# Own tokens feature-major, modulation blocks in pairs and identity products ahead of the loop

**Trace summary.** One profiled execution on the slowest core, in us unless ns is written; L12 is line 12 of the kernel. 1 busy time (PEld: TensorE's weight loads), 2 busy tenths in 40 slices (PEclk: granted clock), 3 DMA queues, 4 the chain that ended last, 5 costly groups with the idle time before them and its releaser, 6 DMA issues.

```text
span 392.9 us, 6046 instructions; the slowest of 8 cores (389.5 to 392.9 us)
## 1 busy us (share of the span) xinstructions
PE 366.6 (93%) x2230; PEld 298.5 (76%) x2230; DVE 211.0 (54%) x465; ACT 178.7 (45%) x368; POOL 88.9 (23%) x84
## 2 busy tenths in 40 slices
PE   0769999999999999999999999999989889999995
PEld 0646767888888888888888888877877778788884
DVE  2352242685676614679324875163698777511654
ACT  3563353763545403625435622434678676501400
POOL 2200000333222011043350620016363645000000
PEclk9889999999999999999999999999999999999999
DMA  6988636158877443863639255042558674500332
GB/s 190 322 270 289 227 150 214 58 184 176 189 131 168 122 148 89 301 202 101 220 101 278 82 147 160 27 128 69 155 147 233 170 236 131 204 12 2 108 111 105
DMA packets 40642, 62.41 MB, mean 159 GB/s; under 512 B 17604, under 2 KB 22212, under 8 KB 39588
## 3 DMA queue, kind: packets, MB, share of 16 engines
q1 hardware_dynamic: 40612, 62.02, 53.2%
HBM read 57.29 MB, written 7.01 MB: 164 GB/s over the span
## 4 chain that ended last, share of the span: by engine, by line
PE 85%; DVE 6%; issue 3%; DMA 3%; ACT 1%; POOL 0%; SPq 0%; DVEq 0%
PE banks L315 23%; PE banks L316 22%; PE banks L317 22%; PE banks L780 4%; PE banks L793 3%; PE banks L815 3%; DMA x_third<-x_rows 3%; PE banks L632 2%; DVE w_a L1171 2%; PE banks L605 2%; DVE scores L1451 1%; PE banks L756 1%; PE banks L582 1%; PE banks L642 1%; DVE act_lo L1473 1%
## 5 line engine op out<-in xcount | busy, mean ns | idle before, releaser
L315 PE MATMUL banks<-w_a,act_hi 128*128 128x512 f32 x160 | 64.2, 401 | 1.7 <-DVE w_b L1171 1.7
L316 PE MATMUL banks<-w_a,act_hi 128*128 128x512 f32 x160 | 63.0, 394 | 0.0
L317 PE MATMUL banks<-w_a,act_lo 128*128 128x512 f32 x160 | 62.9, 393 | 0.0
L907 ACT ACTIVATE w_a<-w_raw 128x512 fp32r<-128x512 f32 x64 | 38.3, 626 | 32.9 <-DMA w_raw<-weights 23.3
L1171 DVE TENSOR_TENSOR w_a<-w_raw,w_a 128x512 fp32r<-128x512 f32 x56 | 40.7, 748 | 20.7 <-ACT w_a L907 20.7
L553 POOL TENSOR_TENSOR bias<-mask,bias 128x440 f32<-128x440 f32 x32 | 37.4, 1176 | 28.9 <-DMA bias<-bias_tables 28.9
L315 PE MATMUL banks<-act_hi,w_a 128*128 128x512 f32 x96 | 38.2, 398 | 0.0
L317 PE MATMUL banks<-act_hi,w_a 128*128 128x512 f32 x96 | 37.5, 390 | 0.0
L316 PE MATMUL banks<-act_lo,w_a 128*128 128x512 f32 x96 | 37.4, 390 | 0.0
L315 PEld LDWEIGHTS banks<-w_a,act_hi 128*128 128x128 f32 x160 | 30.4, 190 | 8.0 <-DVE w_b L1171 1.8
L520 POOL TENSOR_TENSOR h_rstd<-h_meansq,minus_half 128x8 f32<-128x8 f32 x14 | 23.9, 1709 | 53.0 <-DVE h_meansq L1221 53.0
(11 more groups left out here) (134 smaller groups left out, 663.2 us busy)
## 6 DMA issues: line engine op xcount, KB each, us to landing
w_raw<-weights SPq DMA_DIRECT2D x72, 256.0 KB, 4.1
w_mod<-w_mod SPq DMA_DIRECT2D x8, 1024.0 KB, 8.0
bias<-bias_tables SPq DMA_DIRECT2D x32, 220.0 KB, 3.6
x_t<-x_rows SPq DMA_DIRECT2D x8, 512.0 KB, 5.7
w_gate<-w_gate SPq DMA_DIRECT2D x8, 512.0 KB, 6.2
x_cols<-x_columns SPq DMA_DIRECT2D x6, 512.0 KB, 8.2
v_win<-v_rows SPq DMA_DIRECT2D x12, 240.0 KB, 4.4
v_rows<-v_sb SPq DMA_DIRECT2D x32, 80.0 KB
```

The source lines that it names most:

```text
L315: nc.tensor.matmul(bank, left[0], right[0], start=first, stop=False)
L316: nc.tensor.matmul(bank, left[0], right[1], start=False, stop=False)
L317: return nc.tensor.matmul(bank, left[1], right[0], start=False, stop=last)
L907: nc.scalar.activation(w_slot(n)[:, 0, :], raw[n % RAW][:], ACT.Copy).then_inc(w_hi, 1)
```

**Timings so far.**

| What | Before |
|---|---|
| time, median of 3 runs | 394.66 us (392.6 to 395.98) |
| the profiled execution's own time | 394.8 us |
| its span, slowest core | 392.9 us (cores 389.5 to 392.9) |
| PE busy | 366.6 us, 93% |
| DVE, ACT, POOL busy | 211.0, 178.7, 88.9 us |
| chain that ended last | PE 85%, DVE 6%, issue 3%, DMA 3%, ACT 1% |
| moved by DMA | 62.41 MB, mean 159 GB/s |
| 5 to 10 us: PE busy, DMA | 0.00 us, 304 GB/s |
| 20 to 25 us: PE busy, DMA | 3.00 us, 345 GB/s |
| 30 to 60 us: PE busy | 30.00 us |

**Computes.**

```python
def rms_norm(x, g):
    y = x * rsqrt(mean(x * x, axis=-1, keepdims=True) + EPS)
    return y * g

shift, scale, gate = split(silu(cond) @ w_ada + b_ada, 3)     # for c and for c_ctx
h  = rms_norm(x, norm_g) * (1 + scale) + shift                 # x: (4096, 1024)
hc = rms_norm(ctx, norm_g) * (1 + cscale) + cshift             # ctx: (256, 1024)
a_u, a_v, a_g, q, k, v, b_g = split(h @ w_in, 7)               # 7 x 512 columns
ck, cv = split(hc @ w_in[:, KV], 2)
out_a = gelu(a_u) * (w_s mixed over rms_norm(gelu(a_v))) * silu(a_g)
out_b = attention(rms_norm(q), rms_norm(k), v, ck, cv, bias) * silu(b_g)
out = x + gate * (concat(out_a, out_b) @ w_out)
```

**Change tried.** The four own tiles now come from a new input `x_first`, which the host lays out with features on partitions, in four loads of two feature blocks each, into `x_T`. ScalarE squares each block, VectorE adds the squares over the blocks, and four products with a column of ones sum over the partitions. One GpSimd operation makes all four roots; four transposes spread them over partitions, and VectorE multiplies x with them block by block. VectorE makes h and its low part, ScalarE computes the rounded part straight from `x_T`. The modulation blocks are summed in the groups (0), (1), (2, 3), (4, 5), (6, 7), all but the first between the products. TensorE does 36 identity products before the sums and 8 before the loop, into a PSUM bank that is overwritten later. The weight loads come earlier in the queue than before against the modulation loads, and the wait for the weights is now one for each of `w_a` and `w_b`.

```diff
 B_MOD, QUADS = 4, 4
-B_X = ((7, 1), (0, 5), (2, 3), (6, 1))
+B_SUMS, B_FIRST = (0, 1, 2, 3), 3
 B_RSTD = 4
+WARM_UP, WARM_ON = 36, 8
 B_TURN = (1, 2, 3)
 FIRST_K, FIRST_V = (7, 5, 0, 1), (6, 2, 3)
 COL_BANKS, TOK_BANKS = (0, 1, 2, 3), (4, 5, 6, 7)
...
 HALF = KT // 2
+GROUPED = ((0,), (1,), (2, 3), (4, 5), (6, 7))
+SUM_AT = {0: 1, 1: 1, 3: 0, 5: 0}
 STEPS = [[(k, c) for c in range(4)] for k in range(HALF)] + [[(k, c) for k in range(HALF, KT)] for c in range(4)]
 QUERY_TURNS = {0: (0, 1), 1: (2,), 3: (3,)}
...
         return w_split, n + 1 - (len(POOL_SPLITS) if n >= POOL_SPLITS.stop else 0)
-    mod_places = banks[:, B_MOD, 2 * P:2 * P + 2], banks[:, B_MOD, 2 * P + 2:2 * P + 4]
+    def group_of(j):
+        return next(i for i, group in enumerate(GROUPED) if j in group)
+
+    def mod_places(j):
+
+        at = 4 * GROUPED[group_of(j)].index(j)
+        return banks[:, B_MOD, at:at + 2], banks[:, B_MOD, at + 2:at + 4]
...
+            for i in range(2):
+                load_first(i)
             sp.dma_start(cols[:], cols_d).then_inc(cols_in, 16)
-            for t in range(FIRST):
-                load_x(t)
+            for i in range(2, KT // 2):
+                load_first(i)
             load_mod(0)
+            for n in range(2):
+                load_w(n)
             load_mod(1)
-            for j in range(KT):
-                load_w(2 * j)
-                load_w(2 * j + 1)
-                if j + 2 < KT:
-                    load_mod(j + 2)
+            for n in range(2, 4):
+                load_w(n)
+            load_mod(2)
+            for j in range(3, KT):
+                load_mod(j)
+                load_w(2 * j - 2)
+                load_w(2 * j - 1)
+            for n in range(2 * KT - 2, 2 * KT):
+                load_w(n)
...
-            for t in range(FIRST):
-                root_x(t)
+            pool.wait_ge(first_meaned, 1)
+            nc.gpsimd.tensor_tensor(x_rstd[:, 0:FIRST], x_meansq[:, 0:FIRST], minus_half[:, 0:FIRST], ALU.pow
+                                    ).then_inc(first_rooted, 1)
...
             pe.wait_ge(ident_ready, 1)
+            pe.wait_ge(ones_ready, 1)
+
+            def warm(count):
+                for _ in range(count):
+                    nc.tensor.matmul(banks[:, FIRST_K[0], 0:P], ident[:], ident[:], start=True, stop=True)
+
+            warm(WARM_UP)
+            pe.wait_ge(first_added, KT - 1)
             for t in range(FIRST):
-                for half in range(2):
-                    turn_x(t, half)
-
-            def sum_mods(j):
-
-                if j == 0:
+                last = nc.tensor.matmul(banks[:, B_SUMS[t], 0:2], squares_T[:, 0, t * P:(t + 1) * P], ones[:],
+                                        start=True, stop=True)
+            last.then_inc(first_summed, 1)
+
+            def sum_mods(i):
+
+                group = GROUPED[i]
+                if i == 0:
                     pe.wait_ge(cond_made, 1)
                 else:
-                    pe.wait_ge(cols_made, j)
-                pe.wait_ge(wmod_in[j % 3], 16 * (j // 3 + 1))
+                    pe.wait_ge(cols_made, group[0])
+                for j in group:
+                    pe.wait_ge(wmod_in[j % 3], 16 * (j // 3 + 1))
+                places = sorted(j % 3 for j in group)
+                slots = slice(places[0], places[-1] + 1, max(places[-1] - places[0], 1))
                 for k in range(KT):
                     rows = slice(k % QUADS * (P // QUADS), (k % QUADS + 1) * (P // QUADS))
-                    last = nc.tensor.matmul(banks[rows, B_MOD, 0:2 * P], cond_st[:, k, :], w_mod[j % 3][:, k, :],
-                                            start=(k < QUADS), stop=(k >= KT - QUADS))
+                    last = nc.tensor.matmul(banks[rows, B_MOD, 0:2 * P * len(group)], cond_st[:, k, :],
+                                            w_mod[:, slots, k, :], start=(k < QUADS), stop=(k >= KT - QUADS))
                 last.then_inc(mods_summed, 1)
-            def turn_mods(j):
-
-                if j == 0:
+            def turn_mods(i):
+
+                if i == 0:
                     pe.wait_ge(pick_made, 1)
-                pe.wait_ge(mods_taken, j + 1)
-                for s in range(2):
-                    last = nc.tensor.matmul(mod_places[s], mod_part[j % 2][:, s * P:(s + 1) * P], pick[:],
-                                            start=True, stop=True)
+                pe.wait_ge(mods_taken, i + 1)
+                places = sorted(j % 3 for j in GROUPED[i])
+                for j in GROUPED[i]:
+                    for s in range(2):
+                        at = (2 * places.index(j % 3) + s) * P
+                        last = nc.tensor.matmul(mod_places(j)[s], mod_part[i % 2][:, at:at + P], pick[:],
+                                                start=True, stop=True)
                 last.then_inc(mods_turned, 1)
-            for j in range(2):
-                sum_mods(j)
-                turn_mods(j)
+            sum_mods(0)
+            pe.wait_ge(first_rooted, 1)
+            for t in range(FIRST):
+                last = nc.tensor.transpose(banks[:, B_FIRST, t * P:(t + 1) * P],
+                                           x_rstd[:, t:t + 1].to_broadcast([P, P]), ident[:])
+            last.then_inc(first_spread, 1)
+            turn_mods(0)
+            warm(WARM_ON)
             for j in range(KT):
-                pe.wait_ge(w_split, 2 * j + 2)
                 pe.wait_ge(h_split, j + 1)
                 for weights, first_banks, done in ((w_a, FIRST_K, k_done), (w_b, FIRST_V, v_done)):
+                    pe.wait_ge(w_split, 2 * j + 1 + int(weights is w_b))
                     for t, bank in enumerate(first_banks):
+                        if weights is w_a and j in SUM_AT:
+                            if t == SUM_AT[j]:
+                                sum_mods(group_of(j + 1))
+                            if t == SUM_AT[j] + 2:
+                                turn_mods(group_of(j + 1))
                         last = tile_product(t, bank, weights, j)
...
-                if t >= 2:
-                    act.wait_ge(x_squared, x_square_count(t) - 1)
+                if t > FIRST:
+                    act.wait_ge(x_squared, t - FIRST)
                 nc.scalar.activation(junk[:], x_place(t)[:], ACT.Square, accum_out=x_sumsq[:, t:t + 1]
                                      ).then_inc(x_squared, 1)
-
-            def norm_x(t):
-                act.wait_ge(x_rooted, t + 1)
-                nc.scalar.activation(normed_place(t)[:], x_place(t)[:], ACT.Copy, scale=x_rstd[:, t:t + 1]
-                                     ).then_inc(x_normed, 1)
             def take_mods(j):
                 act.wait_ge(mods_summed, j + 1)
                 if j >= 2:
                     act.wait_ge(mods_turned, j - 1)
-                nc.scalar.activation(mod_part[j % 2][:], banks[:, B_MOD, 0:2 * P], ACT.Copy).then_inc(mods_taken, 1)
+                part = slice(0, 2 * P * len(GROUPED[j]))
+                nc.scalar.activation(mod_part[j % 2][:, part], banks[:, B_MOD, part], ACT.Copy).then_inc(mods_taken, 1)
             def tanh_cond():
...
-            def take_x(t, half):
-                act.wait_ge(x_turned, 2 * t + half + 1)
-                nc.scalar.activation(xn_T[:, 4 * half:4 * half + 4, t * P:(t + 1) * P],
-                                     banks[:, B_X[t][half]].rearrange("p (k c) -> p k c", k=4), ACT.Copy
-                                     ).then_inc(x_taken_act, 1)
-
-            def make_first_h(j):
-
+            def square_first(j):
+                act.wait_ge(x_first_in[j // 2], 16)
+                nc.scalar.activation(squares_T[:, j], x_T[:, j], ACT.Square).then_inc(first_squared, 1)
+
+            def take_first():
+                nc.scalar.activation(rstd_bc[:], banks[:, B_FIRST], ACT.Copy).then_inc(first_taken, 1)
+
+            def round_first_h(j):
+
+                act.wait_ge(x_scaled, j + 1)
                 act.wait_ge(cols_made, j + 1)
-                if j == 0:
-                    for half in range(2):
-                        act.wait_ge(*taken(FIRST - 1, half))
-                if j >= 2:
-                    act.wait_ge(h_split, j - 1)
-                nc.scalar.activation(hf[j % 2][:, 0:FIRST * P], xn_T[:, j, :], ACT.Identity, scale=a_col[:, 0, j:j + 1],
-                                     bias=b_col[:, 0, j:j + 1]).then_inc(h_made, 1)
-                act.wait_ge(h_made, j + 1)
-                nc.scalar.activation(act_hi[:, j, 0:FIRST * P], hf[j % 2][:, 0:FIRST * P], ACT.Copy
-                                     ).then_inc(h_rounded, 1)
+                nc.scalar.activation(act_hi[:, j, 0:FIRST * P], x_T[:, j], ACT.Identity, scale=a_col[:, 0, j:j + 1],
...
+            for j in range(HALF):
+                square_first(j)
             tanh_cond()
-            square_x(0)
-            norm_x(0)
-            square_x(2)
-            norm_x(2)
-            take_x(0, 0)
-            norm_x(3)
-            take_x(0, 1)
```

(151 more changed lines are left out.)

16 lines of the change are left out of this document (4 added, 12 removed).

**Estimate beforehand.** The prediction took the kernel, where the change acts, to be bound by the path to its first real product; 5.7 (start) + 1.3 (clock) - 0.3 (loop) = 6.7 us off 394.7 gave 388.0 us, range 385.2 to 392.0.

**Outcome.** Change in run time: -1.3%.

The changed kernel takes 389.95 us (median of four executions; 389.13 to 390.44 without the one named below) against 395.25 us for the kernel before; the ratio is 0.9866, with a 95% interval of 0.9817 to 0.9915. That is 5.3 us less. The profiled execution took 389.13 us.

The account below looks back on a forecast made before the run.

Parts of the forecast that it names:

- That the start saves and the rest passes it on: After the first product: TensorE hardly waits, 4.4 us on the score side at longest, so the start's saving reaches the end.
- That the first product comes 5.7 us earlier: Path to the first product: without per-tile norm, x transposes and second modulation block, low part done at 20.9, 5.7 us saved.
- That identity products give back 1 to 1.5 us of clock: Where products begin, 3.41 us of work at clock 0.67: identity products ahead return 1 to 1.5 us, summed as 1.3.
- That one more block in the loop and the pairs are nearly even: In the loop: seven modulation blocks instead of six cost 1.6 us, summing in pairs gives back about 1.3.
- The way to a slower end, VectorE or the loads falling behind in the loop: Loop: eight steps each stretched 1.2 us lose 9.6 us, ending at 397.6 us; chance 0.06 for slower by over 1%.

**Why the prediction was right, and which term was mis-sized.**

The prediction was 388.0 us, with 385.2 to 392.0 as range; the kernel took 389.95, so the direction and the main mechanism, an earlier start that reaches the end, held, and the gain was 5.3 in place of 6.7 us.

The main cause of the measured 5.3 us is that the first real product starts 3.79 us earlier on the mean of the eight cores (25.40 to 21.61 us). In addition the loop runs 1.22 us shorter from there to the first transposes of normed keys behind it, called the turn (56.03 to 54.81). Their sum, 5.01 us, reaches the end nearly unchanged, and the spans are 5.49 us shorter on the mean (391.26 to 385.77). The last half microsecond is not explained: TensorE's waits on the score side differ by core and run, from 1.5 to 4.7 us.

- *That the start saves and the rest passes it on*: right. From the turn on, the next 105 us take 104.77 to 104.88 us in every kernel.
- *That the first product comes 5.7 us earlier*: this is the step that was off; it came 3.79 earlier on the mean, and 3.71 on the slowest cores (26.59 to 22.88). The steps behind the last square were priced too short, the sums and the root above all. On the slowest core the forecast had 1.5 us from the last added square to the root, and it took 2.4 (15.30 to 17.70), as the four small sums took 1.05 and the root 1.01 us. The spread was forecast to be done at 17.6 and was at 18.97, the low part of h at 20.9 and was at 22.2. Then came 0.7 us in which the 8 identity products, at half clock on this core and three others, still held the queue. The clock has a part in it as well: with enough identity products at the start to keep it on all cores, the work from sum to low part took 6.27 in place of 7.11 us.
- *Where these 3.79 us come from*: the prediction gave all of it to the norm, the transposes and a modulation block that leave the path. 2.03 us are the earlier low part of h (23.28 to 21.25), with the feature-major layout and its one sum; up to half a microsecond of it can be the landing of x, since the last square was added between 13.49 and 14.09 us from run to run. The layout was not run by itself. 1.76 us are the shorter gap from low part to product (2.12 to 0.36), because the first key weights are split ahead and each weight block is waited for by itself, and the 8 identity products keep 0.30 us of that gap. That order alone, put into the kernel before, took 393.16 us, 2.1 less than before; taken out of the changed kernel, it left 390.74 us, 3.7 less than before, with a gap of 1.59 us. So the order is some 30 to 40% of the gain in time.
- *What the early split costs*: the prediction had it nowhere. VectorE does it between the spread of the roots and the scaling of x, which starts 0.65 us behind the spread in the changed kernel and 0.11 us with the order of before. The split shortens the gap by 1.23 us and delays the low part by 0.54.
- *That identity products give back 1 to 1.5 us of clock*: right. On cores at full clock the loop took 54.28 us in the kernel before with its first weights split early, which at an equal clock of 0.66 made no difference to the loop (55.8 to 55.9 us both), and 54.60 in the changed kernel; so the half clock cost 56.03 - 54.28 = 1.75 us before and 54.81 - 54.60 = 0.21 now, 1.54 less. In the mean of the first 5 us the clock rose from 0.62 to 0.95. With the 8 products left out, the way from first product to turn took 1.87 us more. But the shorter gap may do part of this by itself: with the moved weights alone, in the kernel before, the clock was 0.82, in an execution whose clock was higher ahead of the moved work too.
- *That one more block in the loop and the pairs are nearly even*: right. At full clock the loop took 55.91 us with all seven blocks single, 54.60 with three pairs, and 54.28 in the kernel before with its order changed, which has six. So the additional block costs 1.63 us, the pairs give back 1.31, and 0.32 is lost, as forecast. In the time, single blocks show no loss (389.47 us), so the gain of the pairs is shown by the traces alone.
- *The way to a slower end, VectorE or the loads falling behind in the loop*: didn't occur. TensorE has no wait in the loop on the core of the profile.

By these terms: 3.79 + 1.54 - 0.32 = 5.01 us, where the prediction had 5.7 + 1.3 - 0.3 = 6.7.

The clock reading agrees with the Trainium skill, "TensorE: Matmul & The Clock Gate", Part 1: "the default state is throttled, and activity releases the throttle". With no identity products at all, the first sums took 1.84 us instead of 1.05, in a kernel whose TensorE had done nothing before them.

**What to carry to other kernels.**

Look at the gap between the last input and the first product by itself: here nearly half of what a new layout seemed to win was one weight split moved ahead and one joint wait made two. Then look at what the moved operation now stands in front of: the split of 0.69 us held the scaling of x back by 0.54. Identity products kept TensorE's clock on every core only where they lasted until the real work, and they cost once they last longer; their number has to be set from when the data comes, on the slowest core. Here 36 left six of eight cores of the changed kernel at half clock, and 52 held the sums back by 2 us. When a change bundles several parts, read marks on all cores, and compare cores at the same clock: the gap, the first product and a fixed later point told apart parts of 1 us and less that the times of a 390 us kernel did not.

**What the runs showed of the hardware that was not expected.**

- In every run the record of the granted clock reads 1.00 at the beginning, also where TensorE had done nothing yet. Without identity products it read 1.00, on five of eight cores, over stretches in which products of 512 columns started 0.43 us apart (0.23 at full clock) and the first sums took 1.84 instead of 1.05 us. The Trainium skill warns in "TensorE: Matmul & The Clock Gate", section "Seeing it yourself", that these events have been seen to be unreliable; this case agrees, and the spacing of starts is the check.
- Cores of one execution differ: in the changed kernel, two of eight cores kept the full clock from sum to loop and six fell to 0.50 around 16 us, though all run the same instructions. On the former the modulation block took 1.07, the spread 0.65 and the 8 identity products 2.03 us. On the latter the modulation block took up to 1.93 and the spread 1.12; the identity products took 3.76 us on four of them, and 2.03 and 2.06 on the two that were back at the full clock by then.
- One GpSimd power over 128x4 took 1.01 us, where one over 128x1 had taken 0.56.
